# Norm inverse moved within VectorE's order, and one of eight gathered blocks weighed on GpSimd

**Trace summary.** The page is one execution under the profiler, slowest core; times in us unless marked ns, Lnnn a source line. Parts: engine busy times, 40 slices in busy tenths (PEclk is TensorE's granted clock), DMA queues, the critical chain, the costliest instruction groups (busy, mean ns, idle before and its releaser), DMA issues.

```text
span 1592.9 us, 25578 instructions
## 1 busy us (share of the span) xinstructions
PE 1442.5 (91%) x10276; PEld 854.3 (54%) x10276; DVE 712.5 (45%) x1182; ACT 550.3 (35%) x1197; POOL 406.4 (26%) x459
## 2 busy tenths in 40 slices
PE   6498996867999789989979999999999999999995
PEld 3244443534444346654446666666666665666664
DVE  5799994785778636656551111111111120100103
ACT  5233323655677546653341222212222121111103
POOL 2244433685667501004201111111111110000004
PEclk9699997988999989999989999999999999999998
DMA  9666643000000256752111111111111121121102
GB/s 381 214 216 204 207 150 115 1 1 1 1 1 1 106 239 260 310 155 85 53 33 53 53 53 27 52 53 53 53 28 51 53 73 37 42 67 36 36 14 112
DMA packets 93475, 146.59 MB, mean 92 GB/s; under 512 B 3691, under 2 KB 74831, under 8 KB 91143
## 3 DMA queue, kind: packets, MB, share of 16 engines
q1 hardware_dynamic: 81823, 78.43, 15.8%
q0 software_dynamic: 11520, 67.11, 11.7%
q10 hardware_dynamic: 56, 0.01, 0.0%
HBM read 135.91 MB, written 14.04 MB: 94 GB/s over the span
## 4 chain that ended last, share of the span: by engine, by line
PE 60%; DVE 2%; ACT 1%; DMA 1%; POOL 1%; issue 0%; DVEq 0%; POOLq 0%; ACTq 0%
PE psum L1690 46%; PE psum L1657 6%; PE psum L1208 2%; PE psum L1220 2%; PE psum L1246 1%; PE psum L1268 1%; DMA arena<-in_cache_kv_sel,sel_idx 1%; DVE arena L1878 1%; PE psum L806 1%; POOL arena L1643 0%; ACT arena L1342 0%; PE psum L1668 0%; PE psum L1275 0%; PE psum L1726 0%; PE psum L1224 0%
## 5 line engine op out<-in xcount | busy, mean ns | idle before, releaser
L1690 PE MATMUL psum<-arena 128*128 128x384 f16 (+1 forms) x4752 | 734.1, 318 | 5.4 <-POOL arena L1640 2.8
L1690 PEld LDWEIGHTS psum<-arena 128*128 128x128 f16 x4752 | 466.0, 98 | 273.1 <-issue 9.7
L1955 DVE SCALAR_TENSOR_TENSOR arena<-psum,arena 128x384 f32<-128x384 f32 (+1 forms) x66 | 35.4, 536 | 349.4 <-ACT arena L1809 349.4
L1640 POOL TENSOR_TENSOR arena<-arena 128x384 f32 (+1 forms) x66 | 57.7, 874 | 464.6 <-ACT arena L1811 464.6
L2298 PE MATMUL psum<-arena 128*128 128x512 f16 (+1 forms) x768 | 154.4, 362 | 0.0
L1809 ACT ACTIVATE arena<-psum 128x384 f32<-128x384 f32 (+1 forms) x66 | 31.2, 473 | 338.2 <-PE psum L1690 338.2
L1118 POOL TENSOR_TENSOR arena<-arena 128x768 f32<-128x768 f32 (+3 forms) x96 | 129.4, 1362 | 5.0
L995 ACT ACTIVATE arena<-psum,arena 128x384 f32<-128x384 f32 (+3 forms) x192 | 104.7, 554 | 49.7 <-DVE arena L1033 23.1
L2065 POOL DMA_INDIRECT arena<-in_cache_kv_cmp,cmp_idx x64 | 85.4, 1335 | 140.2 <-DVE arena L2229 100.5
L2298 PEld LDWEIGHTS psum<-arena 128*128 128x128 f16 x768 | 76.6, 100 | 73.8 <-issue 6.3
L951 PE MATMUL psum<-arena 128*64 128x256 f32 x528 | 89.4, 420 | 16.4 <-DVE arena L1053 13.6
(11 more groups left out here) (272 smaller groups left out, 1547.3 us busy)
## 6 DMA issues: line engine op xcount, KB each, us to landing
arena<-in_w_gate SPq DMA_DIRECT2D x22, 512.0 KB, 4.0
arena<-in_w_up SPq DMA_DIRECT2D x22, 512.0 KB, 5.2
arena<-in_w_down SPq DMA_DIRECT2D x8, 1408.0 KB, 7.1
arena<-in_x_prompt SPq DMA_DIRECT2D x16, 512.0 KB, 3.6
arena<-in_w_in SPq DMA_DIRECT2D x8, 908.0 KB, 11.8
arena<-in_cache_kv_win SPq DMA_DIRECT2D x8, 512.0 KB
out_y_prompt<-arena SPq DMA_DIRECT2D x8, 512.0 KB, 2.6
out_kv_win_sample<-in_cache_kv_win SPq DMA_DIRECT2D x1, 4032.0 KB
```

Source lines behind the costliest of these rows:

```text
L1640: nc.gpsimd.tensor_tensor(row(1), silu_out[c][:, 0:c1 - c0], row(0), ALU.subtract).then_inc(act_ready, 1)
L1690: ins = pe.matmul(out[:, 0:c1 - c0], w[wp][:, k, :], x[xp][:, k, c0:c1], start=(k == 0 and i == 0), stop=(k == n_k - 1 and i == 2))
```

**Starting point.**

| what | value |
|---|---|
| time, median of 3 runs | 1594.88 us (1594.06 to 1595.04) |
| time of the profiled execution | 1594.73 us |
| span of the profiled execution | 1592.9 us |
| busy: TensorE, VectorE | 1442.5 us (91%), 712.5 us (45%) |
| busy: ScalarE, GpSimd | 550.3 us (35%), 406.4 us (26%) |
| projection and compression | from the start to about 251 us |

**Task.**

```python
h = rms_norm(x, g_pre_mix)                 # x * rsqrt(mean(x*x) + EPS) * g
z = h @ w_in                               # queries, three kinds of keys and values, gates, pooling input
q, kv_s, kv_w = rope(q), rope_kv(kv_s), rope_kv(kv_w)

def compress_blocks(kv, cmp_pos, w_cmp):   # kv: 4096 cached rows of a sequence, found through page_table
    blk = kv.reshape(n, L_CMP, 2, KV_HEADS, HEAD_DIM)            # n blocks of 32 rows
    summ = einsum('nlcgd,lcd->ncgd', blk, cmp_pos)               # weighted sum over the 32 rows
    ...
```

**Modification.** VectorE's reciprocal for tile t + 2 is now taken in tile t, after block 6 and ahead of the PSUM subtractions; the one at the head of the tile, for tile t + 1, goes. The weighing of block 7 of each sequence moves from VectorE to GpSimd, in place in its buffer. GpSimd does it in its loop over the gathers, ahead of the issue of gather k = block + 2, after it has waited for that block's landing; the last one stands behind the loop. VectorE waits for GpSimd's weighing (`pool_weighed`) in place of the landing and only adds the block. GpSimd's wait for the positions' weights moves from behind the loop to ahead of gather 1.

```diff
+        WEIGHED = NCH - 1
+
+        def weigh_rows(eng, k):
+
+            rows = raw[k % RAW].rearrange("p c (k g d) -> p (c k) g d", k=2, g=G)
+            c = k % NCH
+            pos = cmp_pos[:, 2 * CL * c:2 * CL * (c + 1), :].unsqueeze(2).broadcast_to([P, 2 * CL, G, HD])
+            return eng.tensor_tensor(rows, rows, pos, ALU.mult)
...
             for k in range(SB * NCH):
+                due = k - RAW + 2
+                if due >= 0 and due % NCH == WEIGHED:
+                    pool.wait_ge(cmp_loaded[due % RAW], 16 * (due // RAW + 1))
+                    weigh_rows(nc.gpsimd, due).then_inc(pool_weighed, 1)
+                if k == 1:
+                    pool.wait_ge(misc_loaded, 16)
                 if k >= RAW:
 
                     pool.wait_ge(prod_free, k - RAW + 2)
                 nc.gpsimd.indirect_dma_start(raw[k % RAW].rearrange("p c r -> p (c r)"), None, cmp_rows,
                                              bass.IndirectOffsetOnAxis(ap=cmp_idx[:, k:k + 1], axis=0)).then_inc(cmp_loaded[k % RAW], 16)
-            pool.wait_ge(misc_loaded, 16)
+            due = SB * NCH - 1
+            pool.wait_ge(cmp_loaded[due % RAW], 16 * (due // RAW + 1))
+            weigh_rows(nc.gpsimd, due).then_inc(pool_weighed, 1)
...
-                dve.wait_ge(cmp_loaded[k % RAW], 16 * (k // RAW + 1))
+                if c == WEIGHED:
+                    dve.wait_ge(pool_weighed, t + 1)
+                else:
+                    dve.wait_ge(cmp_loaded[k % RAW], 16 * (k // RAW + 1))
                 if c == 0:
                     nc.vector.tensor_tensor(acc, rows, pos, ALU.mult).then_inc(prod_free, 1)
                 else:
-                    step(nc.vector.tensor_tensor(rows, rows, pos, ALU.mult))
+                    if c != WEIGHED:
+                        step(nc.vector.tensor_tensor(rows, rows, pos, ALU.mult))
                     nc.vector.tensor_tensor(cmp_acc, cmp_acc, raw[k % RAW], ALU.add).then_inc(prod_free, 1)
...
                 if more:
-                    if t:
-                        invert(t + 1, 1 - s)
                     gather(t, 0)
                     gather(t, 1)
...
                     gather(t, 5)
                     gather(t, 6)
+                if t + 2 <= NT:
+                    invert(t + 2, s)
                 if t < NT:
                     dve.wait_ge(q_high, t + 1)
```

More of the change, by code:

```diff
@@ L344, in program @@
         qT_saved, uT_saved, kT_saved, z_saved, u_stored = (sem(n) for n in ("qT_saved", "uT_saved", "kT_saved", "z_saved", "u_stored"))
-        prod_free, idx_ready = sem("prod_free"), sem("idx_ready")
+        prod_free, idx_ready, pool_weighed = sem("prod_free"), sem("idx_ready"), sem("pool_weighed")
+        WEIGHED = NCH - 1
[4 more added lines that the diff above has]
+            return eng.tensor_tensor(rows, rows, pos, ALU.mult)
         stored = sem("stored")
```

**Predicted.** VectorE was taken to pace the projection's prompt tiles, TensorE the last tile. Hold 4.3, less 0.9 of lag, plus 1.7 of clock gave +5.1 us on the median 1594.88: 1600.0 us, range 1593 to 1605.

**Effect.** Run time stayed within half a per cent, up by 0.47%.

The kernel after takes 1601.76 us (median of 6, 1600.35 to 1604.67), the kernel before 1595.02 us beside it (median of 6). The recorded ratio is 1.0047, with a 95% interval of 1.0037 to 1.0057 (the two medians alone give 1.0042): some 7 us slower. The profiled execution of the kernel after has a span of 1602.9 us and a time of 1604.67 us, the slowest of its six; its own difference to the profiled execution of before is 10 us, so a sum made from its trace has to be larger than the 6.7 us between the medians.

What follows compares the result with a forecast made beforehand.

Steps and rivals of the forecast that it cites:

- What bounds: Projection stage: VectorE paces prompt tiles at 23.70 us, TensorE's own work 20.80; TensorE sets the last tile, lag 1.63 us.
- The norm inverse: Reciprocal moved 4.6 us sooner in the tile: worth nothing per tile, TensorE's 2.01 us turn wait goes, VectorE should not stall.
- GpSimd's duration: GpSimd's weighing of block 7, 128x1024 float32: 2.1 us taken, the middle of 1.90 to 2.35.
- The hold: VectorE beside GpSimd's weighing: held 1.87 us, saved 1.25, so each tile grows 0.62 us, 4.3 us over seven.
- The gathers behind it: Next sequence's block 1 gather, queued behind GpSimd's weighing: 6.9 us left against a landing of 5.3, no new DMA wait.
- The wait for the positions: GpSimd at gather 1, early in the stage: gathers start some 3 us later, covered by gather 0's landing, costed at nothing.
- the fourth rival: Gather 1's wait for the positions isn't covered: the forecast plus up to 3.3 us, 1603 us; chance 0.08.
- The sign named for it: Profile after, start of the stage: a first landing of gather 1 unchanged near 42 us.
- The clock in the last tile: TensorE's waits joined ahead of the last tile's projection lower its granted clock: +1.7 us.

Runs made afterwards that it cites:

- weigh_only: Kernel after with the reciprocal back at the tile's head, so only the weighing and the positions' wait move: 1601.75 us against 1594.55 before, ratio 1.0050.
- norm_only: Kernel before with only the reciprocal moved, VectorE keeping all eight weighings: 1594.88 us against 1594.55 before, ratio 1.0002.
- beside_psum: Kernel before with GpSimd weighing block 7, started beside VectorE's PSUM subtractions, reciprocal at the tile's head: 1597.06 us, ratio 1.0017 to before.
- two_blocks: Kernel after with the positions' wait ahead of the first weighing and block 3 weighed by GpSimd too: 1613.80 us, ratio 1.0120 to before.
- weigh_again: Repeat of weigh_only on one chip with after_again and weigh_late: 1602.20 us against 1594.15 before, ratio 1.0048.
- after_again: Repeat of the unaltered kernel after, on one chip with weigh_again and weigh_late: 1603.11 us against 1594.15 before, ratio 1.0053.
- weigh_late: weigh_only with GpSimd's wait for the positions put ahead of the first weighing: 1599.43 us against 1594.15 before, ratio 1.0036.
- write_only: Kernel after with the positions' wait ahead of the first weighing and GpSimd zero-filling block 7 instead of weighing it: 1586.58 us against 1594.23 before, ratio 0.9950.

**Why the prediction was right, step by step.**

The forecast was 1600.0 us and slower; measured is 1601.76 us. The mechanism was right, a hold of VectorE by GpSimd's reading; two terms were too small. The steps, by the profiled execution of after:

- **What bounds.** Right: VectorE's seven tiles and then TensorE's last one. From the keys of tile 7 to the first matmul of the last tile are 0.77 us (236.66 to 237.43), as taken. But it is not the moved reciprocal that wins the 0.9 us: the lag is 0.77 us in weigh_only too (236.35 to 237.12), and 1.38 us in norm_only (229.65 to 231.03).
- **The norm inverse.** Right: nothing per tile (norm_only 1.0002). ScalarE and TensorE wait elsewhere, no queue stalls.
- **GpSimd's duration.** 2.35 us alone, the upper end and not the middle of 1.90 to 2.35. Half a block takes 1.27 us, so 0.19 us and 2.1 ns per element: the rate of the dear one of rows 5 (two full inputs) and not of the cheap one (broadcast factor). That the runs of 64 are read twice made nothing cheaper. I should have taken the nearest row by its operands.
- **The hold.** Right in mechanism and, from the duration, in size: 2.35 less 0.3 is 2.05 us (3.27 less 1.22). The net per tile is 0.77 us and not 0.62, over seven tiles 5.4 us and not 4.3. The Trainium skill's rule (SBUF — State Buffer, "Who interferes with whom") is borne out in the parts that bear on this kernel: two SBUF inputs on VectorE are held by a GpSimd operation that reads (3.27 us for 1.22), not by one that only writes (1.23 us beside the fill), and an operation with one SBUF input, the other in PSUM, isn't held (0.69 us in beside_psum).
- **The gathers behind it.** Right for one block a tile: no DMA wait in the steady tiles. two_blocks shows how near that was.
- **The wait for the positions.** Wrong as costed. I had it at nothing, covered by gather 0; it costs 2.0 us at the keys of tile 0 in after, 1.75 and 1.88 in weigh_again and after_again against weigh_late. It was the fourth rival, with up to 3.3 us. The sign named for it, a landing of gather 1 near 42 us, failed: it was usable 10 us later for an issue 3.8 us later, and VectorE's old wait for block 2 took up all but 2 us of that. Its data don't simply stand behind gather 0's: I had compared one landing time with another and left out what else the DMA engines carry. From 40 to 50 us the hardware queue, with the weights and the window copy, still takes 51% of them, the gathers 9%. Why 3.8 us became 10 isn't shown.
- **The clock in the last tile.** 1.69 us in the profiled execution (20.25 less 18.56) against the 1.7 taken. So close a hit is luck: with the same order of the reciprocal the other traces have between nothing (two_blocks, write_only) and 2.2 us (after_again).

Sum for the profiled execution: 2.0 + 5.4 - 0.9 + 1.7 = 8.2 us, which is the shift of the first attention matmul, from 250.74 to 258.95 us. The other 1.8 us of its 10 arise later, 1.1 of them in the attention stage, where nothing was changed; such shares also vary between runs of the kernel before (1592.5 to 1598.9 over all chips). The forecast had the stage end 5 us later. The median difference of 6.7 us lies between the forecast's 5.1 and this 8.2; in after_again, on another chip, it was 9.0 us. That the forecast came within 2 us of the median is in part luck, since it left out 2.0 us for the positions and took the hold 1.1 us too small.

**What to carry to other kernels.**

GpSimd is no free second VectorE. Where both engines read two inputs in SBUF, the moved operation held the busy engine for 2.03 us to spare it 1.25. In this kernel the move paid only where VectorE read PSUM meanwhile. So look first for VectorE's operations with a PSUM input, measure how long they run together, and cut GpSimd's share to that length: half a block under each such stretch turned a loss of 7 us into a gain of 5. A wait put ahead of a queue that issues transfers must be costed at the place where their data are used: here 3.8 us at the issue were 10 us at the first use and 2 us at the keys behind it.

**What the runs showed that I had not expected.**

- GpSimd's elementwise rate depends on the second input: 128x1024 float32 takes 1.90 us with a broadcast factor and 2.35 us with a read tensor (1.67 and 2.1 ns per element), even when each run of 64 of it is read twice.
- A gather issued 3.8 us later (27.53 in place of 23.72 us) became usable 10 us later (52.7 in place of 42.3), though the DMA engines' busy share had fallen from about 1 to 0.7 at 35 us.
- GpSimd's multiplication starts 0.04 to 0.05 us behind the VectorE operation that follows its releaser (116.58 and 105.39 above), while the gather at 110.24 started 0.23 us behind the one at 110.01.
